# The gap ahead of the retention layer: tile by tile, with other places for its weights

### What does this kernel compute?

```python
def modulate(h, shift, scale):
    return h * (1 + scale) + shift
...
def odd_mixer(h, hc, w_in, decay_f, decay_b, w_out, with_ctx):
    cuts = [RET_QK, 2 * RET_QK, 2 * RET_QK + RET_V]
    q, k, v, g = jnp.split(h @ w_in, cuts, axis=-1)
    qc, kc, vc, gc = jnp.split(hc @ w_in, cuts, axis=-1)
...
    return (jax.nn.silu(gate) * y) @ w_out
...
# per layer
    x = x + g1 * y
    x = x + g2 * hier_moe(modulate(rmsnorm(x, norm2_g[layer]), sh2, sc2), *moe_w)
    # the same for the context rows in layer 0; then the next layer starts with
    hx = modulate(rmsnorm(x, norm1_g[layer]), sh1, sc1)
    hc = modulate(rmsnorm(s_ctx, norm1_g[layer]), csh1, csc1)
```

### Which lines change?

Head 0's gate and value weights are loaded ahead of layer 0's results, and its query and key weights behind them; their ring places change, and those of later heads and of the output weights. Head 0's value weights get their low parts on VectorE. Tiles 0 and 1 are combined, normed and turned one after the other, and TensorE makes gate and value of tile 0, then queries, then gate and value of tile 1 behind the turn of tiles 2 and 3. A one-column square root is added on ScalarE.

```diff
     experts(0)
-    for t in range(2):
-        for half in range(2):
-            add("hT", 1, t, half)
+    def turned(tiles):
+        for t in tiles:
+            for half in range(2):
+                add("hT", 1, t, half)
+
+    turned([0])
+    add("rg", 0, 0)
+    turned([1])
+    add("rv", 0, 0)
     add("rq", 0)
-    for t in range(2):
-        add("rg", 0, t)
-    for t in range(2, 4):
-        for half in range(2):
-            add("hT", 1, t, half)
-    for t in range(2):
-        add("rv", 0, t)
+    turned([2, 3])
+    add("rg", 0, 1)
+    add("rv", 0, 1)
     for h in range(R_HEADS):
         for c in range(2):
             add("rk", h, c)
@@ -240,9 +242,22 @@
 U_MOE1 = U_WOUT_O + 16
...
+FIRST_HEAD = (4, 5, 0, 1, 2, 3)
+LATER_HEADS = (0, 1, 4, 5, 2, 3)
+
+
+def place_in_six(j):
+
+    h, m = divmod(j - 12, 6)
+    return (FIRST_HEAD if h == 0 else LATER_HEADS)[m]
+
+
 def split_unit(j):
-    return U_GROUPS_E[j // 2] + j % 2 if j < 12 else U_WIN_O + 4 * ((j - 12) // 2) + j % 2
+    if j < 12:
+        return U_GROUPS_E[j // 2] + j % 2
+    p = (j - 12) // 6 * 6 + place_in_six(j)
+    return U_WIN_O + 4 * (p // 2) + j % 2
 OUT_J = 36
@@ -315,6 +330,7 @@
         mod_rows = sb("mod_rows", [P, 2, 256])
         modT = sb("modT", [P, 2, 2, KC, 2])
...
+        warm = sb("warm", [P, 1])
...
+                m = (LATER_HEADS if h else FIRST_HEAD).index(m)
                 return (job("rq", h), job("rk", h, 1), job("rg", h, 1), job("rg", h, 1),
...
-                eng.wait_ge(s_wout, m + 1)
+                eng.wait_ge(s_wout, LATER_HEADS[m] + 1)
...
             for h in range(R_HEADS):
                 j = 12 + 6 * h
-                columns(w_in_o, split_unit(j), R_QK * h)
-                columns(w_in_o, split_unit(j + 1), D + R_QK * h)
-                if h == 0:
-                    load_results(0)
+                if h:
+                    columns(w_in_o, split_unit(j), R_QK * h)
+                    columns(w_in_o, split_unit(j + 1), D + R_QK * h)
                 for m in range(2):
                     columns(w_in_o, split_unit(j + 2 + m), 2 * D + R_HEADS * R_V + R_V * h + 256 * m)
                 for m in range(2):
                     columns(w_in_o, split_unit(j + 4 + m), 2 * D + R_V * h + 256 * m)
+                if h == 0:
+                    load_results(0)
+                    columns(w_in_o, split_unit(j), R_QK * h)
+                    columns(w_in_o, split_unit(j + 1), D + R_QK * h)
...
             pool.dma_start(A(A_RTAB, 6 * SEQ), ret_c[:, 0:6 * SEQ]).then_inc(s_ret_in, 16)
-            low_values(0)
             for t in range(2, 4):
...
+            high_weights(14, 15, 16, 17)
+            act.activation(warm[:, :], const("ones")[:, 0:1], ACT.Sqrt)
+            weigh_first(0, 0)
+            weigh_first(0, 1)
+            mean_squares([0], None, combined(0))
+            roots(0, 1)
+            weigh_first(0, 2)
+            mean_squares([1], None, combined(0))
+            roots(1, 2)
+            turn_rows(1, [0])
+            weigh_first(0, 3)
+            turn_rows(1, [1])
             high_weights(12, 13)
-            for t in range(3):
-                weigh_first(0, t)
-            mean_squares(range(2), None, combined(0))
-            roots(0, 2)
-            weigh_first(0, 3)
-            turn_rows(1, range(2))
-            high_weights(14, 15, 16, 17)
             mean_squares(range(2, 4), None, combined(0))
             roots(2, 4)
...
-            silu_gate(0)
+            silu_gate(0, [0])
+            keep_values(0, [0])
             turn_rows(1, range(2, 4))
-            keep_values(0, range(2))
+            silu_gate(0, [1])
+            keep_values(0, [1])
...
                 if j >= OUT_J:
-                    pe.wait_ge(s_low, 28 + j - OUT_J + 1)
+                    pe.wait_ge(s_low, 30 + j - OUT_J + 1)
+                elif h == 0:
+                    pe.wait_ge(s_low, 12 + FIRST_HEAD[m] + 1)
                 elif m < 4:
-                    pe.wait_ge(s_low, 12 + 4 * h + m + 1)
+                    pe.wait_ge(s_low, 18 + 4 * (h - 1) + m + 1)
                 else:
-                    pe.wait_ge(s_low_v, 2 * h + m - 4 + 1)
+                    pe.wait_ge(s_low_v, 2 * (h - 1) + m - 4 + 1)
...
+            turn_rows(1, [0])
+            rows_ready([0])
+            ret_g(0, [0])
+            turn_rows(1, [1])
+            ret_v(0, [0])
+            rows_ready([1])
             ret_q(0)
-            ret_g(0)
             turn_rows(1, range(2, 4))
-            ret_v(0, range(2))
+            ret_g(0, [1])
+            ret_v(0, [1])
             rows_ready(range(2, 4))
...
-            def reciprocal_roots(a, b):
+            def mean_with_eps(a, b):
                 ms_count[0] += b - a
                 root_count[0] += 1
                 dve.wait_ge(s_ms, ms_count[0])
                 ts(stat[:, 0, a:b], stat[:, 0, a:b], 1.0 / D, EPS, ALU.mult, ALU.add).then_inc(s_rstd, 1)
+
+            def reciprocal_roots(a, b, begun=False):
+
+                if not begun:
+                    mean_with_eps(a, b)
...
-            def combine(layer, t):
+            def both_experts(layer, t):
                 dve.wait_ge(s_gate, (64, 96)[layer])
                 dve.wait_ge(s_first, 4 * layer + t + 1)
                 y = A(A_Y[t], 2, D)
                 step(stt(y[:, 0, :], y[:, 1, :], gates[:, 1, t:t + 1], y[:, 0, :], ALU.mult, ALU.add))
+
+            def gate_experts(t):
+
+                y = A(A_Y[t], 2, D)
                 if t < 2:
                     step(tt(y[:, 0, :], y[:, 0, :], bc_gate[:, 0, :], ALU.mult))
                 else:
@@ -2099,7 +2140,16 @@
                         half = y[:, 0, D // 2 * i:D // 2 * (i + 1)]
                         ins = tt(half, half, A(A_GATE_C[i], D // 2), ALU.mult)
                     step(ins)
-                tt(res[:, t, :], res[:, t, :], y[:, 0, :], ALU.add).then_inc(s_comb, 1)
+
+            def add_experts(t):
+
+                tt(res[:, t, :], res[:, t, :], A(A_Y[t], D), ALU.add).then_inc(s_comb, 1)
+
+            def combine(layer, t):
+
+                both_experts(layer, t)
+                gate_experts(t)
+                add_experts(t)
             dve.wait_ge(s_gate, 16)
             dve.wait_ge(s_ab, 32)
@@ -2123,16 +2173,23 @@
             overflow(0)
+            low_weights(14, 15, 16, 17)
+            combine(0, 0)
+            both_experts(0, 1)
+            mean_with_eps(0, 1)
+            gate_experts(1)
+            reciprocal_roots(0, 1, begun=True)
+            normed(1, 0)
+            add_experts(1)
+            both_experts(0, 2)
+            mean_with_eps(1, 2)
+            turn_rows(1, 0)
+            reciprocal_roots(1, 2, begun=True)
+            normed(1, 1)
+            gate_experts(2)
+            add_experts(2)
+            turn_rows(1, 1)
             low_weights(12, 13)
-            combine(0, 0)
-            combine(0, 1)
-            reciprocal_roots(0, 2)
-            normed(1, 0)
-            normed(1, 1)
-            turn_rows(1, 0)
-            turn_rows(1, 1)
-            combine(0, 2)
-            low_weights(14, 15)
             combine(0, 3)
             reciprocal_roots(2, 4)
```

More of the change, by code:

```diff
@@ L1080, in combined, with silu_gate @@
                 return lambda t: act.wait_ge(s_comb, base + t + 1)
-            high_weights(12, 13)
-            for t in range(3):
-                weigh_first(0, t)
-            mean_squares(range(2), None, combined(0))
-            roots(0, 2)
-            weigh_first(0, 3)
-            turn_rows(1, range(2))
-            high_weights(14, 15, 16, 17)
+            high_weights(14, 15, 16, 17)
[10 more added lines that the diff above has]
+            turn_rows(1, [1])
+            high_weights(12, 13)
             mean_squares(range(2, 4), None, combined(0))
             roots(2, 4)
-            def silu_gate(h):
-                for t in range(2):
+            def silu_gate(h, tiles=range(2)):
+                for t in tiles:
                     n = job("rg", h, t)
@@ L1564, in ret_q, with ret_g @@
                     by_weights(n, 1, 12 + 6 * h, P * ch, 0, SEQ, bank(n)[:, SEQ * ch:SEQ * (ch + 1)], mark=(ch == 1))
-            def ret_g(h):
+            def ret_g(h, tiles=range(2)):
                 weights_ready(15 + 6 * h)
-                for t in range(2):
+                for t in tiles:
                     n = job("rg", h, t)
@@ L1571, in ret_g @@
                     by_rows(n, 1, 14 + 6 * h, t)
-            turn_rows(1, range(2))
-            rows_ready(range(2))
             def ret_v(h, tiles):
```

### Where does the old version spend its time?

The page is one execution under the profiler, slowest core; times in us unless marked ns, Lnnn a source line. Parts: engine busy times, 40 slices in busy tenths (PEclk is TensorE's granted clock), DMA queues, the critical chain, the costliest instruction groups (busy, mean ns, idle before and its releaser), DMA issues.

```text
span 1252.5 us, 14610 instructions
## 1 busy us (share of the span) xinstructions
PE 962.3 (77%) x6112; PEld 620.5 (50%) x6112; DVE 389.4 (31%) x700; ACT 292.1 (23%) x446; POOL 149.2 (12%) x164
## 2 busy tenths in 40 slices
PE   4799996879949986777538999999996565665641
PEld 2577774444438443434137878787775321222210
DVE  2642116762541110110278524252525200000003
ACT  4411213441111110110162434434621010100002
POOL 2300012100020202010204020202100100000000
PEclk9899997899969999999858999999998686767676
DMA  9957769970339999999671515151576499999973
GB/s 338 303 174 276 263 270 331 382 305 35 153 109 398 418 419 421 420 422 420 233 263 59 167 35 171 51 173 57 182 284 263 154 423 420 421 420 421 422 300 124
DMA packets 89596, 341.39 MB, mean 273 GB/s; under 512 B 10876, under 2 KB 35960, under 8 KB 63288
## 3 DMA queue, kind: packets, MB, share of 16 engines
q1 hardware_dynamic: 78024, 314.86, 64.3%
q0 software_dynamic: 11504, 25.56, 6.1%
HBM read 336.02 MB, written 16.94 MB: 282 GB/s over the span
## 4 chain that ended last, share of the span: by engine, by line
PE 52%; DMA 34%; DVE 9%; SPq 2%; issue 2%; ACT 1%; DVEq 0%; POOLq 0%; POOL 0%; ACTq 0%
PE bank L1180 38%; DMA ring<-in_moe_w_dram 30%; PE bank L1481 4%; PE bank L1186 3%; PE bank L1507 3%; PE bank L1209 3%; DMA ring<-in_ada_w_dram 1%; DMA arena<-y_d 1%; SPq L538 1%; SPq L592 1%; PE bank L1343 1%; DVE soft L1873 1%; DVE stat L1703 1%; DMA arena<-h_d,gidx 1%; DMA y_d<-arena,sidx 1%
## 5 line engine op out<-in xcount | busy, mean ns | idle before, releaser
L1481 PE MATMUL bank<-ring,arena 128*64 128x256 f32 (+1 forms) x2048 | 212.4, 444 | 81.0 <-DMA ring<-in_moe_w_dram 79.0
L1481 PEld LDWEIGHTS bank<-ring,arena 128*64 128x64 f32 (+1 forms) x2048 | 109.5, 136 | 183.9 <-DMA ring<-in_moe_w_dram 129.0
L1507 PE MATMUL bank<-ring,arena 128*64 128x512 f32 (+1 forms) x512 | 101.8, 716 | 57.2 <-DMA ring<-in_moe_w_dram 57.2
L1180 PE MATMUL bank<-ring_parts,hT_parts 128*128 128x512 f32 x352 | 128.5, 395 | 3.1 <-DVE arena_parts L2162 3.1
L1180 PE MATMUL bank<-hT_parts,ring_parts 128*128 128x512 f32 (+1 forms) x288 | 106.8, 371 | 0.0
L2062 DVE TENSOR_TENSOR arena<-bank,arena 128x512 f32<-128x512 f32 x12 | 8.3, 692 | 284.0 <-PE bank L1481 284.0
L1772 DVE TENSOR_TENSOR ring_parts<-ring,ring_parts 128x2048 fp32r<-128x2048 f32 x36 | 81.0, 2289 | 49.0 <-ACT ring_parts L921 49.0
L1180 PE MATMUL bank<-bc_gate_parts,ring_parts 128*128 128x512 f32 (+1 forms) x288 | 89.7, 379 | 7.4 <-DVE hT_parts L1763 4.8
L1180 PE MATMUL bank<-ring_parts,arena_parts 128*128 128x512 f32 x288 | 94.6, 392 | 0.0
L921 ACT ACTIVATE ring_parts<-ring 128x2048 fp32r<-128x2048 f32 x44 | 81.9, 1904 | 54.5 <-DMA ring<-in_w_in_e_dram 44.8
L1186 PE MATMUL bank<-con,arena 128*128 128x128 f32 x384 | 57.8, 313 | 44.8 <-DVE arena L1742 30.4
(11 more groups left out here) (205 smaller groups left out, 1065.8 us busy)
## 6 DMA issues: line engine op xcount, KB each, us to landing
ring<-in_moe_w_dram SPq DMA_DIRECT2D x192, 1024.0 KB, 26.7
ring<-in_ada_w_dram SPq DMA_DIRECT2D x48, 1024.0 KB, 14.1
ring<-in_w_in_o_dram SPq DMA_DIRECT2D x24, 1024.0 KB, 7.8
ring<-in_w_in_e_dram SPq DMA_DIRECT2D x12, 1024.0 KB, 15.2
ring<-in_w_out_o_dram SPq DMA_DIRECT2D x8, 1024.0 KB, 5.6
arena<-y_d SPq DMA_DIRECT2D x6, 1024.0 KB, 8.3
ring<-in_w_out_e_dram SPq DMA_DIRECT2D x4, 1024.0 KB, 8.5
arena<-mod_rows_d POOLq DMA_DIRECT2D x4, 1024.0 KB, 8.4
```

The lines of the kernel that those rows point to most:

```text
L1180: ins = pe.matmul(where, stationary, moving, start=(start and i == 0), stop=(last and i == len(pairs) - 1))
L1481: ins = pe.matmul(bank(n)[S * i:S * (i + 1), c:c + HIDDEN], A(A_XGT + p * D + k * P + S * i, S), unit(u0 + 2 * k + w)[:, HIDDEN * e:HIDDEN ...
L1507: ins = pe.matmul(bank(n)[S * i:S * (i + 1), :], A(A_HIDT + p * 256 + k * P + S * i, S), unit(u0 + 2 * KC + per * p + i)[:, D * k + 512 * ...
```

### How long did it take before?

| | |
|---|---|
| median of 3 runs | 1256.31 us (1255.85 to 1256.9) |
| the profiled execution, its time | 1254.2 us |
| its span in the profile | 1252.5 us |
| mean granted TensorE clock | 0.894 |
| last product of layer 0's experts | 611.66 to 616.9 us |
| first turn, first product of the retention | 641.82 us, 650.34 us |
| TensorE busy, 620 to 650 us | 3.67 of 30.00 us |
| TensorE busy, 690 to 860 us | all of it, to the digits shown |
| DMA, 623 to 645 us / 1020 to 1040 us | 202 to 435 GB/s / 420 GB/s |

### What was predicted before the run?

The prediction took the gap as bounded by a chain through VectorE and ScalarE ending in the turned rows. Of 8.7 us saved about 4 go into TensorE's queue: 1256.3 - 4.5 = 1251.8 us, 8 in 10 between 1248.5 and 1255.5.

### Did it help?

Change in run time: -0.54%.

The changed kernel takes 1250.68 us (median of 6 runs, 1246.39 to 1251.95) against 1256.55 us before (median of 6, 1254.48 to 1259.73). The ratio is 0.9946, with a 95% interval of 0.9929 to 0.9963, so 4.6 to 8.9 us less; the middle is 6.8 us. The profiled execution took 1251.95 us, its span 1250.3 us.

What follows compares the result with a forecast made beforehand.

Steps and rivals of the forecast that it cites:

- GpSimd's subtraction no longer stands beside VectorE's norm: On VectorE before norm 2: moving GpSimd's 9.10 us low value weights to VectorE removes its 8.76 us step.
- About 4 of the 8.7 us saved on that step go into a queue on TensorE: Tile 1's turn queues behind tile 0's gate product until about 653.6 us; VectorE waits, and 4.5 us are left.
- The earlier first product: On TensorE: gate tile 0 starts near 644.5 us instead of 650.3, at half clock, and takes about 8 us.
- the sum: Whole time: 1256.3 - 4.5 = 1251.8 us, counted to where TensorE becomes continuous.
- I expect the results on time: Loads ahead of layer 0's results: value loads move into a stretch at 24 GB/s, with no delay to the results.
- The heads and the last experts unchanged: Behind the gap: heads and last expert stage follow only earlier, their TensorE work and weight bytes being the same.

### Why the prediction came out

The forecast was 1251.8 us, 4.5 us less, from one account of the gap: the time from the end of layer 0's last expert product to the first product behind the turn of tiles 2 and 3, from where TensorE is continuous. It came out at 1250.68 us; the gap itself fell by 5.0 us, from 61.2 to 56.2.

**The main cause: GpSimd's subtraction no longer stands beside VectorE's norm.** Before, a step of VectorE on two numbers per partition took 8.76 us while GpSimd made head 0's value low parts (9.10 us). With this subtraction left out of the kernel before and nothing else moved, the step took 0.17 us, the gap 54.3 us and the whole 9 us less (6 to 12). With it put back on GpSimd in the changed kernel the gap rose from 56.2 to 59.7 us, and two short steps of VectorE took 4.30 and 5.04 us. The Trainium skill has a rule that bears on one of these steps, on the page "SBUF — State Buffer", section "Who interferes with whom": a VectorE instruction with two SBUF inputs contends with a GpSimd instruction that reads SBUF, and the loser waits for the whole of the other. The 4.30 us of a two-input step, which ended with the first of the two GpSimd instructions, agree with it. The steps of 8.76 and 5.04 us do not combine two tensors, so they are no instance of it; that GpSimd held them up rests on the two runs. The 8.76 us lasted through both GpSimd instructions, not one.

**About 4 of the 8.7 us saved on that step go into a queue on TensorE: held.** The forecast had tile 1's turn queue behind tile 0's gate product until 36.7 us after the experts, and the norm of tiles 2 and 3 start at 52.1 us. Measured: the turn began at 36.2 us, VectorE went on with it at 37.1, and the norm began at 51.8 us. VectorE idles 4.56 us and ScalarE 8.28 us for that turn. With the turn placed ahead of the gate product the gap is 50.6 us, 5.6 us less. Of this 1.25 us lie ahead of the first expert rows, which were scaled 11.40 us after the experts there and 12.65 in the changed kernel; the queue's own price is 4.4 us, near the 4 forecast. In that run the norm began 3.1 us before TensorE had finished its products, so TensorE was the limit and had no stall left.

**The earlier first product brings nothing by itself: implied by the sum, shown by the runs.** The first product came at 29.0 us instead of 33.5, the 4.5 us by which the gap was forecast to fall. That the numbers are alike is a coincidence. With tiles 0 and 1 combined, normed and turned as a pair, everything else as changed, the first product is back at 33.6 us and the gap is 2.6 us shorter than with the changed kernel, 53.6 us; the first rows were scaled at the same time in both (12.7 us).

**"I expect the results on time": missed.** The 2 MB of value weights were to fit into a quiet stretch of the DMA. They ran on past it, and the last scatter took 6.11 us instead of 4.54 (4.94 to 6.52 in the three other traces with the early loads, 4.54 again in the one without them). The first tile was scaled 12.65 us after the experts instead of 11.09: 1.6 us later. This term should have been in the sum. The gate product of tile 0 started at 29.0 us where 27.6 was forecast. At its start it waited for GpSimd's half of the row split, done 1.5 us after VectorE's half; the forecast does not name that wait either.

**What was left out in the other direction.** The one-column square root brings ScalarE's table (1.28 us) into idle time; before, this load stood on the chain. And tile 0's gate product took 7.20 us, not 8: the clock rose earlier under it, 0.86 in the window from 650 us where it had been 0.50. By their sizes, 1.28 and 0.8 us, these two about paid for the late results. The forecast has none of the three, so it is luck that they cancel: the mechanism held, but part of the closeness to the measured time was not earned.

**The heads and the last experts unchanged: held, but for 0.8 us.** From the end of the gap to the end of the span it is 574.4 and 574.8 us. The new ring places of the later heads and of the output weights show no effect, as far as single executions that differ by up to 4 us in this stretch can tell.

The whole time fell by 6.8 us by the ratio (4.6 to 8.9), the gap by 5.0. 0.8 us of the difference lie in head 0's first 272 matmuls, behind the gap: they took 59.66 us instead of 60.48, and the granted clock in the window from 675 us was 0.97 where it had been 0.53. The last 1 us is within the interval, and nothing in the traces was found for it.

### What carries over to other kernels?

When a tiny VectorE instruction shows microseconds in a profile, look at what GpSimd reads at that moment, and move or place GpSimd's work before rearranging the rest. When a chain is cut into smaller pieces so that TensorE can start earlier, put the short turns that feed the other engines ahead of the long products in its queue: with the first tile's long product behind the second tile's turn, the first product came 1.9 us later and the gap was 5.6 us shorter, 4.4 of it by the order alone. Count from where the bounding engine becomes continuous, not from its first instruction.

### What did the runs show of the hardware?

VectorE's hold-up was not always one GpSimd instruction long. In the kernel before, the step of 8.76 us began 0.4 us into the first of two subtractions back to back (9.10 us together) and ended with the second. With the subtraction put back on GpSimd in the changed kernel, a two-input step got in between the two, after 4.30 us, and the next step waited for the second. What tells them apart was not tried.

TensorE's turn of 16 blocks took 3.31 to 3.67 us in the three traces where it stood behind a stall of 3.4 to 4.7 us; the granted clock over it was 0.50 to 0.57, near the 1.2 GHz level. It took 1.75 us, with the clock at 1.00, in the three where it followed the products directly. So a stall of 3.4 us cost 1.6 to 1.9 us on top.
